# One decoder layer on 8 cores: order of the mixer evacuation, merging of two half-row moments, last residual, and source of the first gather

## What was changed

Four parts. (1) VectorE copies z ahead of two low splits instead of behind them, and TensorE runs the transposes of softmax steps 2 and 3 ahead of those of z. (2) The merged moments of the two halves come from two products with a constant matrix (mean, mean variance, and half the difference of the means), in place of four that swap the halves and five small VectorE operations. (3) `ALPHA * h` is put into the PSUM bank of the PEER sum by one product before the first row, and the second LayerNorm reads that bank, in place of an addition. (4) The first gather of head 0 takes its row number straight from the best key of each side, which make the best pair; it is issued on `first_pick`, and the others wait for `top_done` as before. Three of the five warm-up products behind row 12 of the last head stay. The new constant is loaded behind the subkeys.

```diff
--- before.py
+++ after.py
@@ -90,7 +90,7 @@
 FIRST_WARM_BANK, WARM_BANK, LATE_WARM_BANK = 6, 0, 4
 KEEP_WARM_FIRST, KEEP_WARM = 10, (5, 4, 8, 6)
 
-PQ_BANKS, PQT_BANKS, SIM_BANKS, FFN_BANK, SWAP_BANK = (2, 3), (0, 4), (5, 1), 6, 7
+PQ_BANKS, PQT_BANKS, SIM_BANKS, FFN_BANK, MEAN_BANK = (2, 3), (0, 4), (5, 1), 6, 7
 
 A_IDENT, A_EYE2, A_GATES, A_ROW_OK, A_PE = 0, P, P + OWN, P + OWN + 3 * HEADS * KC, P + OWN + 3 * HEADS * KC + 1
 A_COLS = A_PE + 2 * PAIRS_IN_BLOCK
@@ -101,7 +101,8 @@
 B_COLS = B_LN_COLS + 2 * KC
 
 
-def layer(nc, xT, xown, xhalf, units, pack_a, pack_b, rel, rel_neg, onehot, ln1, subkeys, u, v, ln2, out, frev_d):
+def layer(nc, xT, xown, xhalf, units, pack_a, pack_b, pairing, rel, rel_neg, onehot, ln1, subkeys, u,
+          v, ln2, out, frev_d):
     ctx = ExitStack()
 
     def sb(name, shape, dt=F32):
@@ -157,6 +158,7 @@
     z_all = sb("z_all", [P, 512])
     z_rows = z_all[0:ZT]
     subk_t = z_all[:, 0:SIDES * N_KEYS].rearrange("p (s k) -> p s k", s=SIDES)
+    pairing_t = z_all[:, SIDES * N_KEYS:].rearrange("p (a m) -> p a m", a=2)
     q_sb = sb("q_sb", [P, R, OWN])
     zp = sb("zp", [P, PG, ZT])
     win_a, win_b = sb("win_a", [P, PG, ZT]), sb("win_b", [P, PG, ZT])
@@ -199,8 +201,9 @@
     gate_sum, gate_rec = small(512, HG), small(516, HG)
     ln_stats, ln_mv, ln_rstd = small(520, D // STAT_COLS, 6), small(544, 2), small(546, 2)
     last_halves = small(548, 2, dt=U32)
-
-    mv_sum, mean_dif, dif_sq, row_mean = small(550, 2), small(552, 1), small(553, 1), small(554, 1)
+    first_pair, first_expert = small(588, 2), small(590, 1, dt=U32)
+
+    both_mv, row_mean, row_var, mean_dif = small(550, 3), small(550, 1), small(551, 1), small(552, 1)
     var2 = small(555, 1)
     neg_max, row_sum, row_scale = (small(556 + 2 * TILES * n, 2 * TILES) for n in range(3))
     neg_max_c, row_scale_c = small(580, TILES), small(584, 2, TILES)
@@ -245,8 +248,10 @@
     last_ready = sem("last_ready")
     last_in = [sem(f"last_in{half}") for half in range(2)]
     row_in = [sem(f"row_in{s}") for s in range(RING)]
-    v_pe, v_dve, ffn_done, half_var, swapped, out_ready, out_saved = (
-        sem(s) for s in ("v_pe", "v_dve", "ffn_done", "half_var", "swapped", "out_ready", "out_saved"))
+    res_ready, pairing_in = sem("res_ready"), sem("pairing_in")
+    first_pick = sem("first_pick")
+    v_pe, v_dve, ffn_done, half_var, averaged, out_ready, out_saved = (
+        sem(s) for s in ("v_pe", "v_dve", "ffn_done", "half_var", "averaged", "out_ready", "out_saved"))
 
     def parts(n):
 
@@ -380,6 +385,7 @@
         load_wq(0)
         sp.wait_ge(zT_ps, 1)
         sp.dma_start(subk_t, subkeys).then_inc(subk_in, 16)
+        sp.dma_start(pairing_t, pairing).then_inc(pairing_in, 16)
         sp.wait_ge(z_done, 1)
         load_wq(1)
         sp.wait_ge(l1_done, 2)
@@ -516,7 +522,7 @@
 
         def ln_sqrt(n):
             act.wait_ge(ln_var, n + 1)
-            nc.scalar.activation(ln_rstd[:, 0:1], var2, ACTF.Sqrt, bias=eps_t[:], scale=0.5).then_inc(ln_std, 1)
+            nc.scalar.activation(ln_rstd[:, 0:1], var2, ACTF.Sqrt, bias=eps_t[:]).then_inc(ln_std, 1)
 
         ln_sqrt(0)
         act.wait_ge(hT_ps, 1)
@@ -712,11 +718,11 @@
         lo(U_W1 + 3)
         rescale(2)
         rescale(3)
-        lo(U_W1 + 4)
-        lo(U_W1 + 5)
         dve.wait_ge(z_done, 1)
         nc.vector.tensor_copy(z_rows, bank[Z_BANK][0:ZT]).then_inc(z_evac, 1)
+        lo(U_W1 + 4)
         copy_pT(1)
+        lo(U_W1 + 5)
         dve.wait_ge(zT_ps, 1)
         nc.vector.tensor_copy(zp[:].rearrange("p g t -> p (g t)"), bank[ZT_BANK][:, 0:PG * ZT]).then_inc(zT_evac, 1)
         lo(U_W1 + 6)
@@ -750,16 +756,12 @@
 
         def both_halves(n):
 
-            other = bank[SWAP_BANK][:, 0:2]
-            dve.wait_ge(swapped, n + 1)
-            nc.vector.tensor_tensor(mv_sum, ln_mv, other, ALU.add)
-            nc.vector.tensor_tensor(mean_dif, ln_mv[:, 0:1], other[:, 0:1], ALU.subtract)
-            dve.drain()
-            nc.vector.scalar_tensor_tensor(out=dif_sq, in0=mean_dif, scalar=0.5, in1=mean_dif, op0=ALU.mult,
-                                           op1=ALU.mult)
-            nc.vector.tensor_scalar(row_mean, mv_sum[:, 0:1], 0.5, None, ALU.mult)
-            dve.drain()
-            nc.vector.tensor_tensor(var2, mv_sum[:, 1:2], dif_sq, ALU.add).then_inc(ln_var, 1)
+            both = bank[MEAN_BANK][:, 0:3]
+            dve.wait_ge(averaged, n + 1)
+            nc.vector.tensor_copy(both_mv, both)
+            dve.drain()
+            nc.vector.scalar_tensor_tensor(out=var2, in0=mean_dif, scalar=mean_dif, in1=row_var, op0=ALU.mult,
+                                           op1=ALU.add).then_inc(ln_var, 1)
 
         mixed = bank[OUT_BANK]
         dve.wait_ge(wout_done, 1)
@@ -790,6 +792,13 @@
             dve.drain()
             for side in range(SIDES):
                 nc.vector.max_index(top_i[:, side, 0:8], top_v[:, side, 0:8], s[side])
+            if i == 0:
+                dve.drain()
+                nc.vector.tensor_copy(first_pair, top_i[:, :, 0])
+                dve.drain()
+                nc.vector.scalar_tensor_tensor(out=first_expert, in0=first_pair[:, 0:1], scalar=float(N_KEYS),
+                                               in1=first_pair[:, 1:2], op0=ALU.mult,
+                                               op1=ALU.add).then_inc(first_pick, 1)
             nc.vector.tensor_tensor(few.rearrange("p (a b) -> p a b", a=8),
                                     top_v[:, 0, 0:8].unsqueeze(2).to_broadcast([P, 8, 8]),
                                     top_v[:, 1, 0:8].unsqueeze(1).to_broadcast([P, 8, 8]), ALU.add)
@@ -885,13 +894,12 @@
             add_rows(i)
         dve.wait_ge(ln2_in, 64)
         dve.wait_ge(ffn_done, 1)
-        nc.vector.tensor_tensor(res2, bank[FFN_BANK][:], res2, ALU.add)
-        dve.drain()
+        summed = bank[FFN_BANK]
         for at in range(0, HALF, STAT_COLS):
-            statistics(at // STAT_COLS, res2[:, at:at + STAT_COLS])
+            statistics(at // STAT_COLS, summed[:, at:at + STAT_COLS])
         moments(HALF // STAT_COLS)
         both_halves(1)
-        nc.vector.scalar_tensor_tensor(out=res2, in0=res2, scalar=row_mean, in1=ln2_t[:, 0], op0=ALU.subtract,
+        nc.vector.scalar_tensor_tensor(out=res2, in0=summed[:], scalar=row_mean, in1=ln2_t[:, 0], op0=ALU.subtract,
                                        op1=ALU.mult)
         deviation(1)
         nc.vector.scalar_tensor_tensor(out=res2, in0=res2, scalar=ln_rstd[:, 1:2], in1=ln2_t[:, 1], op0=ALU.mult,
@@ -950,7 +958,7 @@
         nc.gpsimd.tensor_tensor(h_half, h_half, ln1_t[:, 1], ALU.add)
         pool.drain().then_inc(affine_done, 1)
         nc.gpsimd.tensor_scalar(res2, h_half, ALPHA, 1.0, ALU.mult, ALU.mult)
-        pool.drain()
+        pool.drain().then_inc(res_ready, 1)
 
 
         pool.wait_ge(pv_done, 2)
@@ -958,7 +966,14 @@
         for i in range(HG):
             for table in range(2):
                 for k in range(TOPK):
-                    if table == 0 and k % 8 == 0:
+                    if (i, table, k) == (0, 0, 0):
+
+                        pool.wait_ge(first_pick, 1)
+                        pool.indirect_dma_start(
+                            out=ab[:, k], out_offset=None, in_=u,
+                            in_offset=bass.IndirectOffsetOnAxis(ap=first_expert, axis=0)).then_inc(row_in[k], 16)
+                        continue
+                    if table == 0 and k == (i == 0) or table == 0 and k == 8:
                         pool.wait_ge(top_done, 2 * i + k // 8 + 1)
                     if table == 1:
                         pool.wait_ge(dot_done, TOPK * i + k + 1)
@@ -1144,13 +1159,13 @@
         done.then_inc(z_done, 1)
         transposes(0)
         transposes(1)
+        transposes(2)
+        transposes(3)
         pe.wait_ge(z_evac, 1)
         for g in range(PG):
             done = nc.tensor.transpose(bank[ZT_BANK][:, g * ZT:(g + 1) * ZT], z_rows[:, g * P:(g + 1) * P],
                                        ident[0:ZT, 0:ZT])
         done.then_inc(zT_ps, 1)
-        transposes(2)
-        transposes(3)
         compress(0)
         transposes(4)
         transposes(5)
@@ -1205,14 +1220,13 @@
         project(3).then_inc(wout_done, 1)
         warm(KEEP_WARM[1], WARM_BANK)
 
-        def swap_moments(n):
+        def average_moments(n):
             pe.wait_ge(half_var, n + 1)
-            for half in range(2):
-                done = mm(bank[SWAP_BANK][rows(half), 0:2], ident[:, (1 - half) * OWN:(2 - half) * OWN], ln_mv,
-                          start=True, stop=True)
-            done.then_inc(swapped, 1)
-
-        swap_moments(0)
+            mm(bank[MEAN_BANK][:, 2:3], pairing_t[:, 1], ln_mv[:, 0:1], start=True, stop=True)
+            mm(bank[MEAN_BANK][:, 0:2], pairing_t[:, 0], ln_mv, start=True, stop=True).then_inc(averaged, 1)
+
+        pe.wait_ge(pairing_in, 16)
+        average_moments(0)
         warm(KEEP_WARM[2], WARM_BANK)
```

(16 more changed lines are left out.)

## What the kernel has to compute

```
proj = h @ w_in                       # 1024 -> q, keys, values, gates, z (512 wide)
... attention over compressed, selected and window keys ...
# pool mixer on z: causal mean over 2, 4, 8, 16 tokens, minus identity, times w, times scale
s = c[:, 1:, gi] - c[:, lo, gi];  outs.append(s / cnt[None, :, None] - zf[:, :, gi])
mix = concatenate([nsa_out, pool_out]) @ w_out
h = layer_norm(ALPHA * h + mix, ln1_g, ln1_b)
# PEER: 8 heads, two sides of 128 keys, the 16 best pairs of the 16 best of each side
q = (xf @ wq).reshape(n, 8, 2, 128)
s1, s2 = q[:, :, 0] @ subkeys[0].T, q[:, :, 1] @ subkeys[1].T
v1, i1 = lax.top_k(s1, 16);  v2, i2 = lax.top_k(s2, 16)
cand = v1[..., :, None] + v2[..., None, :];  cand_id = i1[..., :, None] * 128 + i2[..., None, :]
sc, ci = lax.top_k(cand, 16);  eid = take_along_axis(cand_id, ci)
act = gelu(einsum('cd,chkd->chk', x, u[eid]))
ffn = einsum('chk,chkd->cd', softmax(sc) * act, v[eid])
h = layer_norm(ALPHA * h + ffn, ln2_g, ln2_b)
```

## The kernel as it stood

| What | us |
|---|---|
| Time before, median of 3 (range) | 337.61 (337.14 to 340.87) |
| The profiled execution: time / span of its slowest core | 336.65 / 334.6 |
| Spans of the 8 cores | 329.4 to 334.6 |
| Busy: PE / DVE / POOL / ACT | 176.2 / 206.0 / 168.5 / 70.0 |
| Mean of one low split L573 (128x1024) | 1.22 |
| Last issues of gathers end, then the last `v` row lands | 303.4, 322.4 |
| First keys' indices found (L792, the second), `top_done` of head 0 (L841) | 107.94, 110.48 |
| Transposes of the last softmax step (L1105) begin, product of the pool mixer (L1164) begins | 74.52, 75.58 |
| Last product of the output projection ends | 94.67 |
| Gathers of `u` / `v`: issues, median us from issue to landing | 64 / 65, 15.5 / 17.7 |
| Bytes of all gathers | 67.12 MB |

### Its profile

One profiled execution on the slowest core, in us unless ns is written; L12 is line 12 of the kernel. 1 busy time (PEld: TensorE's weight loads), 2 busy tenths in 40 slices (PEclk: granted clock), 3 DMA queues, 4 the chain that ended last, 5 costly groups with the idle time before them and its releaser, 6 DMA issues.

```text
span 334.6 us, 3095 instructions; the slowest of 8 cores (329.4 to 334.6 us)
## 1 busy us (share of the span) xinstructions
PE 176.2 (53%) x905; PEld 79.5 (24%) x905; DVE 206.0 (62%) x461; ACT 70.0 (21%) x149; POOL 168.5 (50%) x158
## 2 busy tenths in 40 slices
PE   5999999499998610006557004585005640003780
PEld 1436763396234300001014001023001100000220
DVE  2743339943042856678636878877888856856344
ACT  4633249535111310031002004002003100004000
POOL 0000003170012588886788887388887778888000
PEclk9999999988888755556557555657556555555998
DMA  7999999999992399999999999999999999999931
GB/s 211 275 303 334 268 267 351 326 335 336 314 270 69 93 307 306 323 322 357 304 344 326 332 334 322 325 313 310 331 323 335 327 324 327 317 335 327 346 124 31
DMA packets 29566, 98.06 MB, mean 293 GB/s; under 512 B 3397, under 2 KB 4165, under 8 KB 29550
## 3 DMA queue, kind: packets, MB, share of 16 engines
q0 software_dynamic: 18448, 67.12, 61.2%
q1 hardware_dynamic: 10542, 29.69, 28.8%
q10 hardware_dynamic: 560, 1.07, 1.5%
HBM read 97.30 MB, written 0.28 MB: 292 GB/s over the span
## 4 chain that ended last, share of the span: by engine, by line
POOL 28%; DMA 27%; PE 13%; DVE 12%; issue 10%; SPq 6%; DVEq 2%; ACT 1%; POOLq 0%
POOL ab L976 28%; DMA ab<-in_v,picks 16%; DMA ab<-in_units 7%; DMA ab<-in_u,picks 4%; DVE c L848 3%; PE bank L1188 3%; PE bank L1282 2%; PE bank L1060 1%; PE bank L1239 1%; PE bank L1112 1%; SPq L354 1%; SPq L326 1%; SPq L350 1%; PE bank L1105 1%; DVE c L573 1%
## 5 line engine op out<-in xcount | busy, mean ns | idle before, releaser
L1282 PE MATMUL bank<-ab,c 128*64 128x512 f32 x132 | 54.6, 937 | 133.4 <-ACT c L550 106.9
L848 DVE CUSTOM_DVE_ANT_0 c<-ab,cmp_in 128x1024 f32<-128x1024 f32 x64 | 78.4, 1225 | 30.6 <-DMA ab<-in_u,picks 25.1
L976 POOL DMA_INDIRECT ab<-in_u,picks x64 | 78.9, 1233 | 34.2 <-issue 15.1
L976 POOL DMA_INDIRECT ab<-in_v,picks x63 | 73.9, 1173 | 17.0 <-issue 17.0
L867 DVE SCALAR_TENSOR_TENSOR c<-ab,picks,c 128x1024 f32<-128x1024 f32 x30 | 38.5, 1284 | 24.6 <-DMA ab<-in_v,picks 22.8
L1282 PEld LDWEIGHTS bank<-ab,c 128*64 128x64 f32 x132 | 10.4, 186 | 171.6 <-ACT c L550 109.3
L914 POOL TENSOR_SCALAR cmp_in<-pack_at 128x16 f16<-128x16 f32 x4 | 1.7, 435 | 50.5 <-DMA cmp_in<-cmp_stage 50.3
L543 ACT ACTIVATE picks<-picks 128x16 f32<-128x16 f32 x4 | 0.9, 218 | 107.6 <-DVEq L850 107.6
L1239 PE MATMUL bank<-c,kT 128*64 128x256 f32 x128 | 19.3, 467 | 0.0
L1239 PEld LDWEIGHTS bank<-c,kT 128*64 128x64 f32 x128 | 12.0, 171 | 9.3 <-issue 4.9
L948 POOL TENSOR_TENSOR bias<-bias 128x512 f32<-128x512 f32 x1 | 1.3, 1266 | 25.5 <-PE bank L1221 25.5
(11 more groups left out here) (190 smaller groups left out, 298.6 us busy)
## 6 DMA issues: line engine op xcount, KB each, us to landing
c<-in_units SPq DMA_DIRECT2D x32, 512.0 KB, 16.3
ab<-in_units SPq DMA_DIRECT2D x10, 512.0 KB, 15.6
ab<-in_units SPq DMA_DIRECT2D x8, 256.0 KB, 6.1
ab<-in_xT SPq DMA_DIRECT2D x8, 256.0 KB, 7.1
ab<-in_v,picks POOLq DMA_INDIRECT x65, 17.7
bias<-bias_line ACTq DMA_DIRECT2D x2, 512.0 KB, 14.4
ab<-in_u,picks POOLq DMA_INDIRECT x64, 15.5
pack_bt<-in_pack_b SPq DMA_DIRECT2D x1, 594.0 KB, 16.2
```

The costliest lines, as they stand in the source:

```text
L848: nc.vector.tensor_tensor_reduce(out=junk, in0=ab[:, k], in1=h, scale=1.0, scalar=0.0, op0=ALU.mult, op1=ALU.add, accum_out=dot[:, i, k:k ...
L976: pool.indirect_dma_start(out=ab[:, k], out_offset=None, in_=(u, v)[table], in_offset=bass.IndirectOffsetOnAxis(ap=expert[:, i, k:k + 1], ...
L1282: done = mm(bank[FFN_BANK][rows(half)], diag[:, (n - 1) % DIAGS], ab[:, k, cols], start=n == 1, stop=(i, k) == LAST)
```

## Expected

A chain of short steps, TensorE in it, was taken to set the time until 111 us, then the gathers on full DMA engines; 2.4 + 0.3 + 0.9 + 0.3 + 0.8 = 4.7 us gave 332.9 us, 8 in 10 between 330.8 and 335.6.

## Measured

Faster: a run takes 0.98% less time than it did.

| | before | changed |
|---|---|---|
| Median of 20 runs, us | 337.54 | 334.73 |
| Ratio, 95% interval | | 0.9902 (0.9874 to 0.993) |
| Profiled execution: time / span of the slowest core | 336.65 / 334.6 | 333.27 / 331.3 |

The changed kernel is faster by 1.0%, 3.3 us (2.4 to 4.3 us). The ratio and these 3.3 us leave out the runs in which a die was slower at a lower granted clock, so they are not the difference of the two medians. 332.9 us was forecast.

What follows compares the result with a forecast made beforehand.

Steps and rivals of the forecast that it cites:

- What bounds the kernel: Short steps until 111 us, then gathers keeping DMA full; starting the gathers earlier ends them earlier by the same amount.
- The place of z: Mixer input: z copied ahead of two splits, so the mixer product moves from 75.6 to about 73.1 us; worth 2.4 us.
- the pause of 4.8 us: Mixer input: TensorE idles 4.79 us for the copy of z, which starts at 64.08 us behind two splits.
- The way to a slower kernel, the clock: Output projection and first query: TensorE granted 0.5 in place of 0.81 costs 8.2 us, giving 341 us; slower by over 1% 0.03.
- The first gather: Start of the gathers: first goes out about 2 us before 111.41; the stream behind, one issue shorter, gains 0.9 us.
- the three operations in front: Ahead of the other gathers' selection: three small operations for the first gather delay that selection by 0.5 us.
- The merge of the moments: Both LayerNorms: one copy and one operation replace a VectorE chain, worth 0.3 us in each.
- The end: After the last row: the addition and its drain, 0.77 us to the next start, go; worth 0.8 us.

Runs made afterwards that it cites:

- the parts alone: Two runs, each against the kernel before: only the new place of z's copy and transposes, ratio 0.9921; only the first gather on its own row number, ratio 0.9931.
- the first delay: The changed kernel with three unused GpSimd additions in front of the first gather; ratio 0.9915 to the kernel before.

## Review

### Why the prediction was right, and where its terms were off

The time fell by 3.3 us (2.4 to 4.3), 4.7 were forecast, and the measured 334.7 us lies in the range. The gain itself was forecast too large: 4.7 us lie above the interval, and a gain of over 1%, which was given 0.74, is not shown (1.0%, 0.7 to 1.3). The main cause is the one that was named: up to the first gathers a chain of short steps sets the time, and the change shortens it. In the mean of the cores the second gather went out at 105.4 us and not at 109.4, and the store was issued 3.8 us earlier. Step by step:

- **What bounds the kernel: right in the main.** It was said that an earlier start of the gathers gives an earlier end, by the same amount. With ten extra additions on GpSimd ahead of the first gather, the second went out 9.1 us later, the last row came 8.1 us later, and the kernel took 341.6 us where without them it took 333.0. The DMA engines are busy to 1.00 at 326 GB/s from 140 to 200 us, 332 before. The last microsecond may be lost: the stream took 210 to 212 us with the early gather and 209 to 210 us without it or with the delay. With one execution for each kernel, that is a hint and stays open.
- **The place of z: the wait was right to a tenth, the clock behind it was not looked at; 2.4 forecast and 2.0 measured.** The forecast was that the product of the mixer would start 2.4 us earlier and then be bound by GpSimd, which ends the mixer's result yT no sooner than before. In the mean of the cores that product came 2.84 us after the start of the last row of yT and now comes 0.42 us after it: 2.4 us. From there to the first LayerNorm's statistics, however, it takes 17.45 us and not 17.06, so that of the 2.4 us 2.0 arrive (19.9 to 17.9 us from yT to the statistics; 17.1 to 17.9 in the five executions of the changed kernel with or without a delay or the old merge, and 18.1 with the place of z alone). With the place of z alone the kernel took 2.7 us less (1.1 to 4.2). By the traces this is the largest term; the times of the parts alone, 2.7 and 2.3 us, do not rank them.
- **Why the product of the mixer was late: mostly the clock.** The prediction named the pause of 4.8 us; behind it the granted clock fell. Before, TensorE ran the compression at a mean of 0.50 to 0.87 between 65 and 70 us on 14 of 16 cores, all behind pauses of 3.0 to 4.8 us; with the new order it is at 1.00 on all 48 cores of six kernels. The two cores of the old order that kept 1.00 had paused 2.3 and 2.4 us and lost only 0.7 us to the new ones. So of the 2.4 us some 1.7 were the clock. That the pause brings the fall is shown by the change of order, with a pause that got shorter on every core; why some pauses are followed by one and others are not stays open. The Trainium skill, page "TensorE: Matmul & The Clock Gate", section "What's actually happening", says that activity releases the throttle and that an idle engine falls to 1.2 GHz; the granted 0.53 and 0.50 on cores 1 and 2 of the kernel before, behind pauses of 3.0 and 4.8 us, agree.
- **The way to a slower kernel, the clock: not where it was feared, but in part ahead of it.** It was feared that a TensorE without its pause would be granted less in the output projection. Between 88 and 94 us every core of the new order shows 1.00, and four of 16 of the old order 0.81. But on 18 of 48 cores of the new order the clock falls to 0.50 shortly after the product of the mixer has started, for a part of 73 to 82 us, and on these the way from yT to the statistics takes 1.5 to 3.3 us longer. No core of the old order fell to 0.50 there. In the mean of the cores these falls cost the changed kernel 1.2 us between the product of the mixer and the statistics (17.45 us, and 16.25 on cores without a fall); before, 0.81 on two cores cost 0.7 us (17.06, and 16.3 on the others). The difference is what takes back the 0.4 us above. The new wait for yT, 1.26 us, stands ahead of these falls, but also on the cores without one; their cause was not tried. Whether the absence of 0.81 in the projection is owed to the order is open as well: the changed kernel shows 0.81 on two cores from 102 us on.
- **The first gather: undersized, 0.9 forecast and 1.6 measured.** The 0.5 us of the three operations in front were right: from the second search for indices to the end of the selection there are 3.15 us, 2.65 before. What was missed is that the first gather starts 1.1 us after the start of the operation that writes its row numbers, and the second 0.43 us. The single gather in front now takes that start on itself. It is not a price of the wait: where the row number was there in time, the first gather still started 1.03 us after GpSimd's operation ahead of it, and 0.90 us behind ten additions.
- **The merge of the moments: the step that failed, 0.6 forecast and nothing measured.** Only VectorE's rows were counted, 0.3 us shorter each time; the products were taken as free. Two products with 128 columns of float32 weights take 0.64 us to VectorE's first operation, the two with 64 columns that swap the halves took 0.33. In the second LayerNorm it is 3.79 us from the statistics to the store with the averages, and 3.78 with the swap put back. With it the kernel was at a ratio of 0.989 to before, against 0.990 for the changed kernel, which is the same within the noise.
- **The end: right, 0.8 forecast and 0.76 measured.** From VectorE's last row of v to the store there were 8.83 us and now there are 8.07, on every core of both kernels. This part and the two warm-up products less were not run alone; that the step is the addition is read from the rows, where the addition and its drain took 0.77 us and are gone. The statistics read the PSUM bank in 0.76 us, as fast as SBUF before (0.75), and the product for the residual runs at 114 us, off the path.
- **A new wait that was not forecast.** GpSimd's affine step had waited for TensorE and now waits for the parameters of the LayerNorm, whose load is issued at 80.4 us and lands at 98.6 (core 5). On three of eight cores this, and no longer VectorE, holds up the first gather. The second gather comes 0.2 to 0.5 us later there than the 15.6 us after the statistics of the others.

The terms measured, 2.0 + 1.6 + 0.8, make 4.4 us. The traces show 3.8 at the store in the mean of the cores, since the stream took 1.0 us longer in the changed kernel's execution and yT came 0.3 us earlier in it. The comparison of many runs gives 3.3 us. That the terms come so near to the forecast 4.7 is in part luck: the 0.6 us of the merge were not there, and 0.7 us more at the first gather made up for them.

### What to carry to other kernels

A pause of TensorE ahead of a dense stretch can cost more by the clock behind it than by its own length (here some 1.7 of 2.4 us): fill it with whatever is ready, and then look whether the order has made a new pause further on, as the one for yT here. When small vector operations are traded for products, count the products with their weight loads: two products of one and two columns behind 128 columns of float32 weights took 0.31 us longer than two behind 64, which is nearly all of the 0.37 us that the shorter chain on VectorE saved. In a stream that keeps the DMA engines full, look to its start and to what follows its end: these are what this change won. Most of a shifted start arrived at the end: 3.0 of 4.0 us in the changed kernel, and 8.1 of 9.1 us with the delay.

### What the runs showed of the hardware

- The granted clock differs from core to core in the same stretch of the same execution (0.50 to 0.87 between 65 and 70 us before), so one core's clock says little.
- Behind a pause of TensorE of 3.0 to 4.8 us the clock was granted at 0.50 on all of 14 cores, behind one of 2.3 or 2.4 us it stayed at 1.00 on both of two.
- Most gathers are issued in 0.94 to 1.16 us of GpSimd's time with 0.27 to 0.31 us between two. The first of all starts 1.1 us after the start of the operation that writes its row numbers, and 0.90 to 1.03 us after GpSimd's arithmetic ahead of it where it had nothing to wait for.
- A GpSimd addition over 316 columns took 1.6 us in the mixer, and one over 320 columns, of a tile to itself, 0.8 us in front of the gathers. Why was not tried, but it spoiled the first delay: a cost is better read at the place where it will stand.
